# One transformer block on eight cores: bias rows, warm-up, ring slots and key chunks changed together

## What was changed

The ring has 8 slots instead of 6; room comes from a smaller scratch for descriptors and from tensors that share places. The chooser of slots prefers, among those free by now, the one that must be given up earliest. In the first three quarters of the diff keys a chunk takes two heads and an eighth of the columns, so that h, now laid out by eighths with its high and low part side by side, gives one slot after every second chunk. The one-hot matmul is turned: distances lie on partitions (5 matmuls of 128 x 12, one copy), heads are innermost in DRAM, and the rows are read back as one run of 8 KB for each partition; the scores then read the bias with a stride of 4 elements. The loads of the table, the one-hot and the constants are issued only once the fifth part of x has landed. The warm-up has 36 matmuls instead of 14.

```diff
@@ -41,15 +41,21 @@
 HALF = UNIT // 2
 LATE = 4
 HB = 3
-WARM_UP = 14
+WARM_UP = 36
 GN = 3 * NH
-BROW = 576
+BROWS, KINDS = 5, 3
+BROW = P * BROWS
 QUARTERS = 4
 CHUNKS = QUARTERS * DH
+EIGHTHS = 2 * QUARTERS - 2
 FPAIRS = 6
 GCOL = {"mix": 0, "ff": KT, "final": 2 * KT, "head": 3 * KT, "lam": 3 * KT + 8, "pe": 3 * KT + 12}
 NCOLS = 3 * KT + 12 + 2 * CL
-BASE_SLOTS = 6
+BASE_SLOTS = 8
+SCRATCH = 2048
 UNITS_OF = {("C", 0): 4, ("K", 0): 4, ("V", 0): 4, ("W1", 0): 8}
@@ -161,27 +167,25 @@
-PLACES = {
+PLACES = {f"eighth{e}": (CHUNK_AT[2 * e + 2], HALVES, 1) for e in range(EIGHTHS)}
+PLACES.update({
     "nsa_bias": (LAST["W1", 0], AT[("V", 0), 5], 1),
     "diff_bias": (LAST["W1", 0], CHUNK_AT[9], 1),
     "low": (AT[("K", 0), 2], LAST["FA", 0], 1),
     "high": (AT[("K", 0), 2], CHUNK_AT[CHUNKS - 3], 1),
-    "quarter0": (CHUNK_AT[DH], HALVES, 2),
-    "quarter1": (CHUNK_AT[2 * DH], HALVES, 2),
-    "quarter2": (CHUNK_AT[3 * DH], HALVES, 2),
     "after_nsa": (CHUNK_AT[NSA_AT + TILES], HALVES, 3),
     "after_diff": (FIRST["PX", 0], HALVES, 1),
     "own": (FIRST["PX", 0], LAST["UD", 1], 1),
     "splits": (FIRST["PX", 0], FIRST["UD", 0], 1),
     "roots": (FIRST["PX", 0], HALVES, 1),
     "after_vd": (LAST["VD", 1], HALVES, 2),
-}
+})
 PLACE_OF = [name for name, (_place, _until, count) in PLACES.items() for _ in range(count)]
-QUARTERS_AT, REST_AT = BASE_SLOTS + PLACE_OF.index("quarter0"), BASE_SLOTS + PLACE_OF.index("after_nsa")
+EIGHTHS_AT, REST_AT = BASE_SLOTS + PLACE_OF.index("eighth0"), BASE_SLOTS + PLACE_OF.index("after_nsa")
 VD_AT = BASE_SLOTS + PLACE_OF.index("after_vd")
-PAIRED = [(0, 1), (2, 3), (4, 5), (QUARTERS_AT, QUARTERS_AT + 2), (QUARTERS_AT + 4, VD_AT), (VD_AT + 1, QUARTERS_AT + 1),
-          (QUARTERS_AT + 3, QUARTERS_AT + 5), (REST_AT, REST_AT + 1), (REST_AT + 2, REST_AT + 3)]
+PAIRED = [(n, n + 1) for n in range(0, BASE_SLOTS, 2)] + [(EIGHTHS_AT + n, EIGHTHS_AT + n + 1) for n in range(0, EIGHTHS, 2)]
+PAIRED += [(VD_AT, VD_AT + 1), (REST_AT, REST_AT + 1), (REST_AT + 2, REST_AT + 3)]
 FIRST_PAIRED = UNIT_NO[("FA", 0), 0]
 FREE_AT = {}
@@ -194,9 +198,13 @@
         free.append((place, BASE_SLOTS + i, until))
         FREE_AT[BASE_SLOTS + i] = place
     of, before = [], []
+    now = -1
     held = {}
     for u in range(FIRST_PAIRED):
-        chosen = min(f for f in free if DONE_AT[u] <= f[2])
+        able = [f for f in free if DONE_AT[u] <= f[2]]
+        now = max(now, min(able)[0])
+        chosen = min((f for f in able if f[0] <= now), key=lambda f: (f[2], f[0], f[1]))
         free.remove(chosen)
         slot = chosen[1]
         of.append(slot)
...
@@ -263,9 +270,8 @@
         put(dve, half, "squares", group)
     put(act, 4, "own_square")
     put(dve, 4, "own")
-    for n in range(3):
-        put(pe, 1 + n, "bias", n)
-        put(dve, 1 + n, "bias", n)
+    put(pe, 5, "bias")
+    put(dve, 5, "bias")
     put(pe, 6, "ss")
     put(dve, 6, "rstd")
     put(act, 6, "rstd")
@@ -396,7 +402,7 @@
                          * (BUCKETS - MAX_EXACT)).astype(np.int32)
     bucket = np.where(n < MAX_EXACT, n, np.minimum(large, BUCKETS - 1))
     last = OWN * core + OWN - 1
-    rel = np.concatenate([last - np.arange(BROW), last - (CL - 1) - np.arange(BROW)])
+    rel = last - np.arange(BROW).reshape(P, BROWS).T.reshape(-1)
     row = np.where((rel < 0) | (rel >= S), BUCKETS, bucket[np.clip(rel, 0, S - 1)])
     return (np.arange(BUCKETS + 1)[:, None] == row[None, :]).astype(np.float32)
@@ -405,7 +411,7 @@
     PE_AT, ACT_AT, DVE_AT, STEPS = schedule()
     ctx = ExitStack()
     with ctx:
-        bias_d = nc.dram_tensor("bias_d", [NH + DH, 2 * BROW], F32).ap()
+        bias_d = nc.dram_tensor("bias_d", [KINDS, BROW * PAIRS], F32).ap()
         KB = 1024
         base = (nc.sbuf_base + 63) // 64 * 64
...
@@ -603,9 +609,17 @@
             engine.wait_ge(piece_free[BANK[piece]], PIECE_NO[piece] + 1)
-        def lo_tile(kt):
-
-            return (kt + KT // QUARTERS) % KT
+        def h_hi(kt):
+            return h[:, kt // 2, 0, kt % 2, :]
+        def h_lo(kt):
+            return h[:, kt // 2, 1, kt % 2, :]
+        def chunk_tiles(k):
+            if k < 2 * EIGHTHS:
+                return [(2 * (k % 2) + j // 2, 2 * (k // 2) + j % 2) for j in range(4)]
+            return [(k % DH, KT - 4 + j) for j in range(4)]
         def landed(engine, half):
...
@@ -633,8 +649,8 @@
                 elif name in ("low", "high"):
                     sp.wait_ge(blk_ready, 12)
                     sp.wait_ge(roots_done, 1)
-                elif name in ("quarter0", "quarter1", "quarter2"):
-                    sp.wait_ge(d_chunk_done, DH * (int(name[-1]) + 1))
+                elif name in [f"eighth{e}" for e in range(EIGHTHS)]:
+                    sp.wait_ge(d_chunk_done, 2 * (int(name[-1]) + 1))
                 elif name == "after_nsa":
                     sp.wait_ge(pv_done, TILES)
                 elif name == "after_diff":
@@ -672,7 +688,7 @@
             for u in range(FIRST_PAIRED, UNITS - LATE, 2):
                 slot_free(u)
                 slot_free(u + 1)
-                sp.dma_start(raw_pair[PAIR[u]][:, :], stream_pairs[(u - FIRST_PAIRED) // 2]).then_inc(pair_landed[PAIR[u]], 16)
+                sp.dma_start(raw_pair[PAIR[u]][:, :], stream_pairs[(u - FIRST_PAIRED) // 2]).then_inc(w_landed[SLOT[u]], 16)
             for u in range(UNITS - LATE, UNITS):
                 slot_free(u)
                 for part in range(2):
@@ -686,27 +702,29 @@
         @block.gpsimd
         def _(pool):
+            pool.wait_ge(x_landed[4], 16)
             pool.dma_start(tab[0:BUCKETS, :], table).then_inc(tab_landed, 16)
             pool.dma_start(oh[:, :], onehot).then_inc(oh_landed, 16)
             pool.dma_start(cst[:, :, :], consts).then_inc(cst_landed, 16)
-            pool.wait_ge(x_landed[2], 16)
             pool.dma_start(wg[:, :, :], w_gate).then_inc(wg_landed, 16)
             pool.dma_start(w2[:, :, :, :], w2_in).then_inc(w2_landed, 16)
-            pool.wait_ge(brow_ready, 3)
-            pool.dma_start(bias_d, brow[:, :]).then_inc(brow_stored, 16)
+            pool.wait_ge(brow_ready, 1)
+            w = BROWS * PAIRS
+            pool.dma_start(bass.AP(bias_d.tensor, 0, [[w, P], [P * w, KINDS], [1, w]]), brow[:, :, :, :].rearrange("p k n h -> p k (n h)"))\
+                .then_inc(brow_stored, 16)
             pool.wait_ge(brow_stored, 16)
             pool.wait_ge(half_done, READ_BY["nsa_bias"] + 1)
-            w = 2 * BROW
             sides = [slice(side * OWN, (side + 1) * OWN) for side in range(2)]
             for side, rows in enumerate(sides):
-                pool.dma_start(bias[rows, 0:PAIRS, :],
-                               bass.AP(bias_d.tensor, side * w, [[1, OWN], [2 * w, PAIRS], [1, S]])).then_inc(bias_landed, 16)
-            pool.dma_start(cbias[:, :, :], bass.AP(bias_d.tensor, BROW, [[CS, NC_], [w, NH], [1, OWN]])).then_inc(bias_landed, 16)
+                pool.dma_start(n_bias[rows, :, :], bass.AP(bias_d.tensor, side * P * w, [[PAIRS, OWN], [1, S * PAIRS]])).then_inc(bias_landed, 16)
+            pool.dma_start(cbias[:, :, :, :].rearrange("c s n h -> c s (n h)"),
+                           bass.AP(bias_d.tensor, (CL - 1) * PAIRS, [[CS * PAIRS, NC_], [P * w, 2], [1, OWN * PAIRS]])).then_inc(bias_landed, 16)
             pool.wait_ge(half_done, READ_BY["diff_bias"] + 1)
             for rows in sides:
-                pool.dma_start(bias[rows, PAIRS:PAIRS + DH, :],
-                               bass.AP(bias_d.tensor, NH * w, [[1, OWN], [w, DH], [1, S]])).then_inc(d_bias_landed, 16)
+                pool.dma_start(d_bias[rows, :, :], bass.AP(bias_d.tensor, 2 * P * w, [[DH, OWN], [1, S * DH]])).then_inc(d_bias_landed, 16)
             pool.wait_ge(half_done, READ_BY["splits"] + 1)
             pool.dma_start(x2[:, :, :], own_pairs).then_inc(x2_landed, 16)
...
@@ -810,6 +827,7 @@
             def d_queries(half, b, part):
                 k = DH * b[1] + part
                 if k == 0:
                     pe.wait_ge(turn_taken, TURN_NO["Q", 1] + 1)
@@ -818,9 +836,13 @@
                     pe.wait_ge(u_lo_ready, k)
                 landed(pe, half)
                 w = raw[SLOT[UNIT_NO[b, part // 2]]]
-                for side in range(2):
-                    c = part % 2 * HALF + side * COLS
-                    t = mm(ob[1][side * OWN:(side + 1) * OWN, :], q_t[:, NH + 2 * part + side, :], w[:, c:c + COLS], start=True, stop=True)
+                heads = 2 if k < 2 * EIGHTHS else 1
+                wid = COLS // heads
+                for n in range(heads):
+                    for side in range(2):
+                        c = part % 2 * HALF + (2 * n + side) * wid
+                        q = NH + 2 * chunk_tiles(k)[n * 2][0] + side
+                        t = mm(ob[1][side * OWN:(side + 1) * OWN, n * wid:(n + 1) * wid], q_t[:, q, :], w[:, c:c + wid], start=True, stop=True)
                 return t
             def rows_of_x(half, b, part):
@@ -857,18 +879,16 @@
```

(89 more changed lines are left out.)

## What the kernel has to compute

```python
def reference(x, ...):                      # x: 1 x 512 x 2048, all float32
    h = rms_norm(x, norm_mix_g)
    q_n, kc, vc, ksl, vsl, kw, vw, g_n, q_d, k_d, v_d, g_m = split(h @ w_in)
    # 8 heads over 2 groups: compressed blocks, selected blocks, window (512)
    o_nsa = nsa_mixer(q_n, compress(kc), compress(vc), ksl, vsl, kw, vw, sigmoid(g_n), table[:, :8])
    # 4 heads, two softmaxes each: softmax(q1 k1 + bias) - lam * softmax(q2 k2 + bias), times v
    o_d = rms_norm(diff_mixer(q1, q2, k1, k2, v_d, lam, table[:, 8:]), head_g) * (1 - lam_init)
    g_a, g_b = split(sigmoid(g_m))
    x = x + (g_a * (o_nsa @ w_up_nsa) + g_b * (o_d @ w_up_diff)) @ w_out
    a, b = split(rms_norm(x, norm_ff_g) @ w_ff_in)
    x = x + (silu(a) * b) @ w_ff_out
    return rms_norm(x, norm_final_g)
# bias: table[t5_bucket(i - j)], 32 buckets, 12 heads; it depends on the distance i - j alone
```

## Baseline

| | |
|---|---|
| time, median of 3 runs | 868.55 us (866.43 to 870.49) |
| profiled execution, its own time | 867.91 us |
| span of its slowest core | 866.0 us (the eight: 859.1 to 866.0) |
| granted TensorE clock, mean of the cores | 0.919 to 0.958 |
| busy of the span | PE 84%, PEld 42%, DVE 17%, ACT 15%, POOL 1% |
| moved by DMA | 274.07 MB in 30498 packets, mean 316 GB/s |

### Its profile

One profiled execution on the slowest core, in us unless ns is written; L12 is line 12 of the kernel. 1 busy time (PEld: TensorE's weight loads), 2 busy tenths in 40 slices (PEclk: granted clock), 3 DMA queues, 4 the chain that ended last, 5 costly groups with the idle time before them and its releaser, 6 DMA issues.

```text
span 866.0 us, 7959 instructions; the slowest of 8 cores (859.1 to 866.0 us)
## 1 busy us (share of the span) xinstructions
PE 727.5 (84%) x3462; PEld 363.7 (42%) x3462; DVE 144.7 (17%) x254; ACT 131.2 (15%) x219; POOL 8.4 (1%) x18
## 2 busy tenths in 40 slices
PE   7999999999999999999997667766757666676766
PEld 6776676665455565687332122212212133121211
DVE  3866112120112222552100000000000000000001
ACT  4742111211122323324000000000000000000000
POOL 1000000000000000000000000000000000000000
PEclk8999999999999999999998998998998999998999
DMA  8938999998999999999999999999999999999994
GB/s 244 334 119 246 313 336 338 322 305 277 289 335 336 341 266 335 336 324 336 317 338 344 340 341 344 341 338 338 340 336 335 342 339 338 340 343 341 344 331 156
DMA packets 30498, 274.07 MB, mean 316 GB/s; under 512 B 3635, under 2 KB 3635, under 8 KB 6656
## 3 DMA queue, kind: packets, MB, share of 16 engines
q1 hardware_dynamic: 29232, 269.56, 93.1%
q0 software_dynamic: 1232, 4.01, 2.0%
HBM read 272.98 MB, written 0.58 MB: 316 GB/s over the span
## 4 chain that ended last, share of the span: by engine, by line
PE 70%; DMA 19%; another core or an unknown queue 9%; issue 1%; DVE 0%; ACT 0%; SPq 0%; DVEq 0%; ACTq 0%
PE ob L793 36%; PE acc L742 16%; DMA raw_pair<-in_stream_pairs 15%; PE acc L947 5%; DMA raw<-in_stream_last 3%; PE acc L839 3%; PE acc L856 2%; PE ob L823 2%; PE ob L808 2%; DMA x_t<-in_x_turned 1%; PE misc L1000 1%; PE ob L934 1%; PE tw L971 1%; PE tw L911 1%
## 5 line engine op out<-in xcount | busy, mean ns | idle before, releaser
L793 PE MATMUL ob<-raw_pair,h_t 128*64 128x512 f32 (+1 forms) x768 | 187.3, 636 | 85.3 <-DMA raw_pair<-in_stream_pairs 84.3
L793 PEld LDWEIGHTS ob<-raw_pair,h_t 128*64 128x64 f32 x768 | 59.7, 154 | 207.2 <-issue 116.7
L793 PE MATMUL ob<-raw_pair,f_t 128*64 128x512 f32 x320 | 82.9, 665 | 39.5 <-DMA raw_pair<-in_stream_pairs 36.5
L793 PE MATMUL ob<-raw,x_own 128*64 128x512 f32 x384 | 87.2, 598 | 0.0
L793 PEld LDWEIGHTS ob<-raw_pair,f_t 128*64 128x64 f32 x320 | 23.6, 151 | 97.6 <-DMA raw_pair<-in_stream_pairs 50.8
L742 PE MATMUL acc<-h_hi,w_lo 128*128 128x512 f32 x128 | 52.1, 407 | 5.1 <-DVE h_lo L1278 5.1
L742 PE MATMUL acc<-h_lo,w_hi 128*128 128x512 f32 x128 | 50.8, 397 | 0.0
L742 PE MATMUL acc<-h_hi,w_hi 128*128 128x512 f32 x128 | 50.7, 396 | 0.0
L1510 DVE SCALAR_TENSOR_TENSOR tw_in<-ob,ff_rstd,silu 128x512 f32<-128x512 f32 (+1 forms) x6 | 4.2, 706 | 261.5 <-PE ob L793 261.5
L793 PEld LDWEIGHTS ob<-raw,x_own 128*64 128x64 f32 x384 | 25.6, 137 | 46.6 <-issue 46.4
L1271 DVE TENSOR_TENSOR w_lo<-raw,w_hi 128x1024 fp32r<-128x1024 f32 x24 | 28.8, 1219 | 55.6 <-ACT w_hi L1039 55.5
(11 more groups left out here) (195 smaller groups left out, 661.7 us busy)
## 6 DMA issues: line engine op xcount, KB each, us to landing
raw_pair<-in_stream_pairs SPq DMA_DIRECT2D x64, 2048.0 KB, 51.9
raw<-in_stream SPq DMA_DIRECT2D x119, 1024.0 KB, 14.3
raw<-in_stream_last SPq DMA_DIRECT2D x8, 512.0 KB, 39.4
x_t<-in_x_turned SPq DMA_DIRECT2D x3, 1024.0 KB, 18.5
bias<-bias_d POOLq DMA_DIRECT2D x4, 512.0 KB, 12.3
raw<-in_stream SPq DMA_DIRECT2D x2, 512.0 KB, 9.9
x_t<-in_x_turned SPq DMA_DIRECT2D x2, 256.0 KB, 9.6
x_t<-in_x_turned SPq DMA_DIRECT2D x1, 512.0 KB, 11.4
```

What stands on the lines that cost most here:

```text
L793: t = mm(bank[side * OWN:(side + 1) * OWN, 0:wid], left, w[:, c:c + wid], start=kt == 0, stop=kt == KT_OF.get(b[0], KT) - 1)
```

## Expected

TensorE was taken to bound the kernel up to about 368 us, the weight stream behind that. Slots 6.2, eighths 2, warm-up 2 and bias loads 4 make 14 us off the end: 854.5 us, range 847 to 862.

## On the chip

New time over old: 0.9954, so close to no change.

| | before | changed |
|---|---|---|
| time, median of 20 runs each, same chip | 867.42 us | 864.05 us |
| ratio to before, 95% interval | | 0.9954 (0.9939 to 0.9969) |
| span of the slowest core, profiled execution | 866.0 us | 862.2 us |
| median span of the eight cores, profiled execution | 862.8 us | 855.8 us |

The account below looks back on a forecast made before the run.

Parts of the forecast that it names:

- the two parts: Up to about 368 us TensorE is busy without a pause; behind that the weight stream binds at 339 GB/s.
- an early lead lasts until the stream binds: From the early standstill on: 2.1 MB sent ahead of TensorE, 6.2 us, stay ahead until the weight stream binds.
- the two extra slots: Ring of the weight stream: two more slots let 2.1 MB go out ahead, 6.2 us at 339 GB/s.
- where the lead meets the next full ring: Later in the weight stream: part of the summed 14 us may be lost there; no size given.
- The eighths: Near 195 to 225 us: a place opens after two chunks instead of four, taking away about 2 us of standstill.
- The warm-up: First 48 key matmuls: a warm-up reaching them gives back about 2 us of lower clock, and slots come free earlier.
- The forecast's way to a slower end: 72 slow warm-up passes hold the first key matmul back 4.6 us, other stalls follow; end near 873 us; slower 0.03.
- The bias loads: Both bias loads: longer, better aligned rows give back half of 4.2 us at the second, as much at the first: some 4 us.
- stall TensorE: In the scores: strided bias reads, part of the way to a slower end near 873 us; slower 0.03.

Follow-up runs that it names:

- the first five experiments: Changed kernel with 6 slots (0.9955); before with 8 slots (0.9979); two products of three in changed (0.9837), in before (0.9952); changed with 6 slots, 14 warm-up matmuls (0.9985).
- the sixth: The kernel before with 36 warm-up matmuls instead of 14, nothing else; ratio to the kernel before 1.0007 (0.9989 to 1.0026).
- the fifth: The changed kernel with 6 ring slots instead of 8 and 14 warm-up matmuls instead of 36; ratio to the kernel before 0.9985 (0.9971 to 0.9998).

## Afterwards

### Why the prediction was wrong

**What bounds the two parts was right in kind, not in its border.** The forecast said that TensorE is busy without a pause up to about 368 us and that behind it the weight stream binds. TensorE's pauses are small in both kernels (0.7 us from 195 to 217 us) until about 455 us, where it begins to wait for weights, so the border was set nearly 90 us too early. The DMA share stays 1.00 at 339 GB/s from 500 to 700 us, and although the granted clock of TensorE fell there from 0.91 to 0.80 in the slowest core, the stream kept its rate.

**The step that failed: that an early lead lasts until the stream binds.** The forecast gave the two extra slots 6.2 us and added them in full. It named a loss "where the lead meets the next full ring", but took nothing off for it. The early half came true: the queue's standstill from 43 to 65 us shrank from 14.3 to 6.1 us, and the median core's stream was about 10 us ahead from 80 to 250 us. But between 300 and 335 us the queue, which had never stood there, stood still for 7.7 us. It had come so far ahead that it waited for places that only TensorE opens, while it works through the diff key chunks, and TensorE was hardly earlier: 320.62 instead of 321.37 us at the tenth of the 16 chunks in the slowest cores, 318.3 instead of 320.9 us in the median ones. The lead of 12.2 us at weight unit 80 of the stream was 5.0 us at unit 88. Two extra slots do not help there: unit 85 was issued at 321.4 instead of 321.5 us. In the changed kernel it waits for the end of the tenth chunk, in the kernel before for the end of the first mixer, 2.8 us sooner in the order of TensorE's work, so the new choice of places took back TensorE's own gain.

**The main cause of the small gain is this cap, and the runs show it.** With the two slots taken out of the changed kernel the ratio to before stayed 0.9955, against 0.9954 with them. With the slots alone in the kernel before, the gain was 1.8 us (0 to 3.7), and a late standstill of 6.3 us appeared. With one of three products left out of the chunks, TensorE reached the tenth chunk 9.4 us earlier, the standstill vanished, and the changed kernel became 10.1 us faster. So its end is set by when the chunks open places. The same cut gave the kernel before 4.2 us: it was held back by the openings too, but less. How the cap divides among the single openings is not shown, as no run moved one alone.

**The eighths.** The forecast gave 2 us of the standstill near 195 to 225 us to loading sooner, because a place opens after two chunks instead of four. That standstill went from 16% to 10% of 195 to 217 us, 3.5 to 2.2 us, but it is the same lead, and it is lost at the same place. Bias rows, eighths and the new order of slots together made 1.3 us (0.2 to 2.5), measured with 6 slots and the short warm-up.

**The warm-up.** Its mechanism was right: the first 48 key matmuls took 11.5 us instead of 13.4. The section "What's actually happening" of the page "TensorE: Matmul & The Clock Gate" of the Trainium skill says that the engine's clock has two rates, 1.2 GHz after idleness and 2.4 GHz after activity; the trace agrees, with a granted clock of 0.71, a mean of time at both rates, from 10 to 21.6 us after the pause ahead of the key matmuls, and 1.00 with the long warm-up in the same kernel. But alone it was worth nothing that can be measured (ratio 1.0007, 0.9989 to 1.0026). In the slowest core TensorE then waited for a weight unit that landed at 24.7 us; in the median core it was 1.6 us earlier at the third group of 24 matmuls, and the median span fell by 1.0 us. Together with the small loads moved behind the input and the shorter bias work it was worth 1 us by the landing of the stream and 2.6 us by the ratio. The forecast's way to a slower end, that the 72 passes hold the key matmuls back, did not happen: they took 9.65 us and ended at 10.7 us, ahead of the data.

**The bias loads were mis-sized.** The forecast gave 4 us for rows of 8 KB instead of 2 KB, half of an excess of 4.2 us at each load. At the first load there was no such excess: at 339 GB/s its 1.11 MB take 3.3 us, and it held the engines for 4.3 us before and 4.5 us after. For the second load the forecast had read the highest of the eight cores, 7.3 us; their median was 6.4 us before and 4.3 us after. In three other executions with rows of 2 KB it was 5.2 to 5.4 us, and in two with rows of 8 KB at the same time of the run, near 300 us, 4.8 and 4.9 us. So the longer rows freed about 2 us in the one pair of profiles and about half a microsecond in the others, less 0.5 us or so at the first load in the pair, and in the changed kernel they lie ahead of the late cap. The section "DMA Optimizations" of the page "Perfetto Trace Analysis" of the Trainium skill expects that going from pieces of 2 KB to 8 KB can raise throughput much; here the second load agrees in part and the first does not.

**Slowest core and the others.** In the profiled executions the median core gained 6.9 us and the slowest 3.8 us. The time is that of the slowest. In the changed kernel that is core 1, whose TensorE is late from the start: its granted clock from 10 to 21.6 us is 0.85, where the other seven show 1.00, and weight unit 85 goes out at 323.4 us, where it goes out at 319.9 to 322.7 us in the others. In each of the eight profiled executions the cores with a late unit 85 tend to be those whose last unit lands late (correlation 0.72 to 0.93). That fits the cap; why a core is late is open.

### What to carry to other kernels

When a queue of loads runs ahead of the engine that frees its places, its lead is worth only what is left of it at the tightest later opening: go through every later stretch and ask whether the queue, so many us earlier, would still find a place, before any term is added to the sum. A stretch whose DMA share is 1.00 today is no proof, as the kernel before had 1.00 from 300 to 335 us and the earlier stream 0.78. Loads in one queue go out in order, so a single unit on a place that opens late holds all behind it: look at which place each one takes, too. Terms that each shift an engine and its supply are not additive either: a longer warm-up gave nothing in the timed core while the data came late, and something once the supply had moved. And a cost read in one core, like the 7.3 us of a load, should be read in all eight before half of it is promised.

### What was not expected of the hardware

Two loads of nearly the same bytes in rows of the same length do not cost the same: in one execution of the kernel before, 1.11 MB of bias rows held the engines for 4.3 us near 165 us and 1.05 MB for 7.3 us near 300 us, and the latter for 5.2 to 7.3 us depending on the core.

Reading an operand with a stride has a price on VectorE. The instruction that adds the bias to a tile of 128 x 512 scores took 692 ns with the bias row contiguous, and 1060 ns (first mixer) and 1102 ns (diff heads) with the bias read at a stride of 4 elements. The rows, before and then after (count, busy us, mean ns, idle us before):

```profile
L1422 DVE CUSTOM_DVE_ANT_0 z<-tw,bias 128x512 f32<-128x512 f32 x8 | 5.5, 692 | 35.0 <-PE tw L971 35.0
L1389 DVE CUSTOM_DVE_ANT_0 z<-z,bias 128x512 f32<-128x512 f32 x4 | 2.8, 692 | 0.1
```

```profile
L1439 DVE CUSTOM_DVE_ANT_0 z<-tw,n_bias 128x512 f32<-128x512 f32 x8 | 8.5, 1060 | 34.9 <-PE tw L987 34.9
L1406 DVE CUSTOM_DVE_ANT_0 z<-z,d_bias 128x512 f32<-128x512 f32 x4 | 4.4, 1102 | 0.1
```

That is 4.6 us in all over 12 instructions. The forecast feared that it would stall TensorE; it did not, as TensorE was busy without a pause from 217 to 430 us in both kernels.

The rate of the stream differs by more than this change is worth. From 500 to 700 us it moved 339 to 341 GB/s in the cores of the first chip, before and after the change, and 343 to 345 GB/s in the slowest core of each of the first five experiments, over 1% more. In the sixth, on the same chip as the fifth, cores 6 and 7 moved 340 GB/s and the other six 344 to 345. So only ratios to the kernel before on the same chip are compared here.
